# GLA log gates evaluated one iteration ahead in a hybrid-layer kernel on 8 Trainium2 cores

## The edit

The log-gate product of tile i moves into the main product of the same iteration (after its second eighth; the fifth in the first iteration), and writes bank b7 (bank 3 for the last tile). ScalarE evaluates the softplus of tile i+1 at the end of iteration i, behind the square root of the RG-LRU, under the table that is loaded there; two table loads per iteration are left of four. VectorE splits the gates of tile i+1 behind `b`, ahead of the scan. `suffix` follows the first gate product, ahead of `keys`. The running sum of gates is kept unsplit in a tile of its own, so that one addition per tile takes the place of two. On VectorE, the decayed keys and the input gate now follow the weight of the square root, and the convolution goes to the end of the iteration. After the loop the last tile's `zg`, `keys` and `suffix` stand behind q(0), and the rest is put in another order.

```diff
+        gs = at("gla_g_sum", D0 + 4 * QK, QK)
+        def z_bank(i):
+            return b7 if i < NPT - 1 else banks[:, 3]
...
             def zg(i):
...
-                else:
-                    pe.wait_ge(er_done, i)
-                mm(b6, glr[:, tokens(i)], wgs, start=True, stop=True).then_inc(zg_mm, 1)
+                elif i < NPT - 1:
+                    pe.wait_ge(kd_done, i)
+                else:
+                    pe.wait_ge(ti_done, KB - 2)
+                mm(z_bank(i), glr[:, tokens(i)], wgs, start=True, stop=True).then_inc(zg_mm, 1)
             def keys(i):
...
-                    pe.wait_ge(rt_done, 1)
-                else:
-                    pe.wait_ge(kd_done, i)
+                if i < NPT - 1:
+                    pe.wait_ge(g_done, i + 1)
+                pe.wait_ge(kd_done, i)
...
                 for k in range(KB):
                     rg_main(j, k)
-                    if k == 0 and j > 2:
-                        suffix(j - 3)
                     if k == 0 and j == 2:
                         token_sums()
+                    if k == (4 if j == 2 else 1):
+                        zg(j - 2)
                 gate(j - 2, 0)
-                zg(j - 2)
+                suffix(j - 2)
                 keys(j - 2)
                 gate(j - 2, 1)
...
             q(0)
-            suffix(NPT - 2)
+            pe.wait_ge(er_done, NPT - 1)
+            zg(NPT - 1)
+            keys(NPT - 1)
+            suffix(NPT - 1)
+            pe.wait_ge(g_done, NPT)
+            gate(KB - 2, 0)
             q(1)
-            keys(NPT - 1)
-            gate(KB - 2, 0)
-            zg(NPT - 1)
             q(2)
             gate(KB - 2, 1)
             q(3)
-            suffix(NPT - 1)
             key(0)
+            key(1)
             gate(KB - 1, 0)
-            key(1)
+            key(2)
             zown()
-            key(2)
             gate(KB - 1, 1)
             key(3)
...
# ScalarE, once before the loop (tile 0) and then at the end of each iteration
+            def log_gates(i):
+                act.wait_ge(zg_mm, i + 1)
+                act.wait_ge(gl_done, i)
+                if i > 0:
+                    act.wait_ge(gsum_done, 3 * i - 2)
+                a(tz, z_bank(i), ACT.Abs).then_inc(abs_done, 1)
+                act.wait_ge(abs_done, i + 1)
+                a(tz, tz, ACT.Exp, scale=-1.0).then_inc(expz_done, 1)
+                act.wait_ge(expz_done, i + 1)
+                a(tz, tz, ACT.Ln, bias=1.0).then_inc(lnz_done, 1)
+            log_gates(0)
...
             for j in range(2, KB + 2):
                 m, i = j - 2, j - 2
+                if j + 2 < KB:
+                    rg_hi(j + 2)
                 act.preload_act_table_set(TANH_EXP)
...
-                    a(tz, b6, ACT.Abs).then_inc(abs_done, 1)
-                    act.wait_ge(abs_done, i + 1)
-                    a(tz, tz, ACT.Exp, scale=-1.0).then_inc(expz_done, 1)
-                    act.preload_act_table_set(LN_EXP)
-                    act.wait_ge(expz_done, i + 1)
-                    a(tz, tz, ACT.Ln, bias=1.0).then_inc(lnz_done, 1)
-                    if j + 2 < KB:
-                        rg_hi(j + 2)
-                    if j == KB:
-                        q_copy(1)
-                    act.preload_act_table_set(TANH_EXP)
+                    act.wait_ge(R_mm, i + 1)
+                    act.wait_ge(kd_done, i)
+                    a(er, b6, ACT.Exp, scale=1.0 / 16).then_inc(er_done, 1)
...
# (th, av, rt of the RG-LRU now stand here, ahead of the tanh of the input gate)
...
                 a(th, th, ACT.Exp, scale=0.5).then_inc(mult_done, 1)
+                if i + 1 < NPT:
+                    log_gates(i + 1)
+                if j < KB:
+                    conv_start(j)
...
# VectorE
-                    dve.wait_ge(R_mm, i + 1)
-                    if i == 0:
-                        v.tensor_copy(gsh, gh.bitcast(F32)).then_inc(gsum_done, 1)
-                        v.tensor_copy(gsl, gl.bitcast(F32)).then_inc(gsum_done, 1)
-                    elif i < NPT - 1:
-                        v.tensor_tensor(tz, tz, gsh.bitcast(F32), ALU.add).then_inc(gsum_done, 1)
-                        dve.wait_ge(gsum_done, 4 * i - 1)
-                        v.tensor_tensor(tz, tz, gsl.bitcast(F32), ALU.add).then_inc(gsum_done, 1)
...
+                if i < NPT - 1:
+                    if i == 0:
+                        v.tensor_copy(gs, tz).then_inc(gsum_done, 1)
+                    else:
+                        v.tensor_tensor(gs, gs, tz, ALU.add).then_inc(gsum_done, 1)
                     dve.wait_ge(R_mm, i + 1)
+                    dve.wait_ge(gsum_done, 3 * i + 1)
+                    v.tensor_copy(gsh, gs).then_inc(gsum_done, 1)
+                    dve.wait_ge(gsum_done, 3 * i + 2)
+                    v.tensor_tensor(gsl, gs, gsh.bitcast(F32), ALU.subtract).then_inc(gsum_done, 1)
...
                 v.memset(av[:, C_S - 1:C_S], 0.0).then_inc(a_fixed, 1)
-                if j < KB:
-                    conv(j)
+                if i < NPT:
...
+                    v.scalar_tensor_tensor(blk(KD, t, QK), b7, rtok2[:, t:t + 1], er, ALU.mult, ALU.mult).then_inc(kd_done, 1)
+                if m < KB - 1:
+                    input_gate(m)
+                if KB - 2 <= m + 1 < KB:
+                    columns_split(m + 1)
...
                 v.tensor_copy(b[:, C_S - 1:C_S], par("h0", m)).then_inc(b_done, 1)
+                if i + 1 < NPT:
+                    log_gates(i + 1)
...
                 v.tensor_copy(o[:, W - 1:W], th[:, C_S:T]).then_inc(h_kept, 1)
+                if j < KB:
+                    conv(j)
```

More of the change, by code:

```diff
@@ L583, in suffix @@
             def suffix(i):
+                if i == 0:
+                    pe.wait_ge(der_done, 8)
                 pe.wait_ge(gl_done, i + 1)
@@ L588, in suffix @@
                 if i > 0:
-                    pe.wait_ge(gsum_done, 4 * i - 2)
+                    pe.wait_ge(gsum_done, 3 * i)
                     mm(b6, ones_r, gsh, start=False, stop=False)
@@ L1055, in _ @@
                 if i < NPT:
[L1056 to L1060, removed]
-                    a(tz, b6, ACT.Abs).then_inc(abs_done, 1)
-                    act.wait_ge(abs_done, i + 1)
-                    a(tz, tz, ACT.Exp, scale=-1.0).then_inc(expz_done, 1)
-                    act.preload_act_table_set(LN_EXP)
-                    act.wait_ge(expz_done, i + 1)
-                    a(tz, tz, ACT.Ln, bias=1.0).then_inc(lnz_done, 1)
-                    if j + 2 < KB:
-                        rg_hi(j + 2)
-                    if j == KB:
-                        q_copy(1)
-                    act.preload_act_table_set(TANH_EXP)
+                    act.wait_ge(R_mm, i + 1)
+                    act.wait_ge(kd_done, i)
+                    a(er, b6, ACT.Exp, scale=1.0 / 16).then_inc(er_done, 1)
+                if j == KB:
+                    q_copy(1)
+                act.wait_ge(tr_done, m + 1)
+                act.wait_ge(h_kept, 2 * m)
+                act.wait_ge(b_done, 2 * m)
+                a(th, rt, ACT.Tanh, scale=d(4, m), bias=d(4, m)).then_inc(th_done, 1)
+                a(av, rt, ACT.Exp, scale=d(2, m), bias=d(2, m)).then_inc(av_done, 1)
+                a(rt, rt, ACT.Exp, scale=d(3, m), bias=d(3, m)).then_inc(a2_done, 1)
+                if j == KB:
+                    q_copy(2)
                 if j == KB - 2:
@@ L1079, in _ @@
                     a(view3(it), bB, ACT.Tanh, scale=0.5, bias=d(1, m)).then_inc(ti_done, 1)
[L1080 to L1093, removed]
+                if m == KB - 2:
                     q_copy(3)
-                if j < KB:
-                    conv_start(j)
-                if m == KB - 2:
                     tokens_hi(0)
@@ L1391, in _, with log_gates @@
             token_factors()
+            low_rank_lo()
             wk_lo(2)
             conv(1)
-            low_rank_lo()
+            def log_gates(i):
+                dve.wait_ge(lnz_done, i + 1)
+                v.scalar_tensor_tensor(tz, z_bank(i), 0.0, tz, ALU.min, ALU.subtract).then_inc(g_done, 1)
+                dve.wait_ge(g_done, i + 1)
+                dve.wait_ge(R_mm, i)
+                v.tensor_copy(gh, tz).then_inc(gh_done, 1)
+                dve.wait_ge(gh_done, i + 1)
+                v.tensor_tensor(gl, tz, gh.bitcast(F32), ALU.subtract).then_inc(gl_done, 1)
+            log_gates(0)
             wk_lo(3)
@@ L1411, in _ @@
                     evacuate(j)
[L1412 to L1418, removed]
                 if j + 2 < KB:
@@ new lines, in _ @@
+                if i < NPT - 1:
+                    if i == 0:
+                        v.tensor_copy(gs, tz).then_inc(gsum_done, 1)
+                    else:
+                        v.tensor_tensor(gs, gs, tz, ALU.add).then_inc(gsum_done, 1)
+                    dve.wait_ge(R_mm, i + 1)
+                    dve.wait_ge(gsum_done, 3 * i + 1)
+                    v.tensor_copy(gsh, gs).then_inc(gsum_done, 1)
```

(13 more changed lines are left out.)

## The program it belongs to

```python
xn = _rmsnorm(x, p['norm1_g'])
z = jnp.einsum('btd,de->bte', xn, p['w_in'])
rg_x, rg_y, q, k, v, g_lr, g_out, m_a, m_b = jnp.split(z, split_points, axis=-1)

# RG-LRU
xc, new_rg_buf = _causal_dwconv(rg_x, rg_buf, p['rg_conv_w'], p['rg_conv_b'])
r = jax.nn.sigmoid(xc @ wa + ba)
i = jax.nn.sigmoid(xc @ wx + bx)
log_a = -RG_C * r * jax.nn.softplus(-lam)
a = jnp.exp(log_a)
b = jnp.sqrt(-jnp.expm1(2.0 * log_a)) * (i * xc)
h = scan(a, b)                      # h[t] = a[t] * h[t-1] + b[t]

# GLA
zg = jnp.einsum('btr,rk->btk', g_lr, p['gla_w_gate']) + p['gla_b_gate']
log_alpha = jax.nn.log_sigmoid(zg) / GLA_TAU
# state: sum over tokens s of k[s] * exp(sum of log_alpha of the tokens behind s) times v[s]
```

## Where the time went without the edit

| | |
|---|---|
| median of 3 runs | 552.22 us (550.02 to 571.22) |
| profiled execution, its own time | 550.47 us |
| span of its slowest core | 548.9 us (all cores 545.1 to 548.9) |
| TensorE matmul busy | 523.0 us, 95% |
| VectorE busy | 309.7 us, 56% |
| ScalarE busy | 267.5 us, 49% |
| chain that ended last | PE 67%, DVE 17%, issue 6%, ACT 5%, DMA 4% |
| TensorE, sum of all waits for VectorE's low half of the log gates | 5.1 us in 2 waits, the longest 3.1 |
| other TensorE waits of the loop and its end | rg_r 1.2, rg_ext 0.6 + 0.3, keys_x 1.4, weights by DMA up to 1.0 us |

### Its profile

One profiled execution on the slowest core, in us unless ns is written; L12 is line 12 of the kernel. 1 busy time (PEld: TensorE's weight loads), 2 busy tenths in 40 slices (PEclk: granted clock), 3 DMA queues, 4 the chain that ended last, 5 costly groups with the idle time before them and its releaser, 6 DMA issues.

```text
span 548.9 us, 10698 instructions; the slowest of 8 cores (545.1 to 548.9 us)
## 1 busy us (share of the span) xinstructions
PE 523.0 (95%) x3689; PEld 487.5 (89%) x3689; DVE 309.7 (56%) x562; ACT 267.5 (49%) x434; POOL 68.1 (12%) x75
## 2 busy tenths in 40 slices
PE   7999999997999979999999999999999999999992
PEld 6978999996998878878767999999999999999992
DVE  3999799999979889674324514011225555552011
ACT  4966588876779898542323213000135555552000
POOL 0282244054040241000000000000000000000000
PEclk9999999999899999999999999999999999999997
DMA  8913311010110379522243448999888999998873
GB/s 205 317 40 116 116 50 48 1 48 11 39 55 0 98 237 341 185 79 76 73 154 120 156 153 254 307 284 299 295 251 264 305 295 283 296 286 279 290 245 39
DMA packets 28132, 95.90 MB, mean 175 GB/s; under 512 B 3352, under 2 KB 5208, under 8 KB 28080
## 3 DMA queue, kind: packets, MB, share of 16 engines
q1 hardware_dynamic: 25392, 86.67, 50.3%
q0 software_dynamic: 2400, 7.94, 4.2%
q10 hardware_dynamic: 288, 0.61, 0.4%
HBM read 93.54 MB, written 1.71 MB: 174 GB/s over the span
## 4 chain that ended last, share of the span: by engine, by line
PE 67%; DVE 17%; issue 6%; ACT 5%; DMA 4%; DVEq 1%; SPq 0%; ACTq 0%
PE banks L692 39%; PE banks L522 6%; PE banks L524 6%; PE banks L523 6%; PE banks L814 3%; DMA w_raw<-in_w 3%; DVE rg_mult L1481 2%; DVE rg_xc L1319 2%; DVE rms_factor L1286 2%; DMA x_raw<-in_x 2%; DVE rg_mult L1449 1%; DVE x_tokens_lo L1406 1%; DVE gla_softplus L1440 1%; DVE rg_i_b L1476 1%; PE banks L837 1%
## 5 line engine op out<-in xcount | busy, mean ns | idle before, releaser
L692 PE MATMUL banks<-xn,w_raw 128*128 128x131 f32 x768 | 87.5, 275 | 0.5 <-DMA w_raw<-in_w 0.5
L692 PEld LDWEIGHTS banks<-xn,w_raw 128*128 128x128 f32 x768 | 86.9, 189 | 0.9 <-issue 0.8
L692 PE MATMUL banks<-xn_own,w_raw 128*128 128x131 f32 (+1 forms) x640 | 82.1, 278 | 1.5 <-DMA w_raw<-in_w 1.0
L692 PEld LDWEIGHTS banks<-xn_own,w_raw 128*128 128x128 f32 x640 | 78.2, 190 | 4.0 <-issue 2.6
L522 PE MATMUL banks<-x_hi,w_hi 128*128 128x348 f32 x192 | 64.2, 334 | 2.3 <-DVE x_lo L1268 1.6
L523 PE MATMUL banks<-x_lo,w_hi 128*128 128x348 f32 x192 | 63.4, 330 | 0.0
L524 PE MATMUL banks<-x_hi,w_lo 128*128 128x348 f32 x192 | 63.1, 329 | 0.0
L692 PE MATMUL banks<-ffn_act,w_raw 128*128 128x129 f32 x384 | 44.0, 274 | 0.0
L692 PEld LDWEIGHTS banks<-ffn_act,w_raw 128*128 128x128 f32 x384 | 43.5, 191 | 0.0
L522 PEld LDWEIGHTS banks<-x_hi,w_hi 128*128 128x128 f32 x192 | 37.3, 194 | 4.3 <-issue 3.9
L523 PEld LDWEIGHTS banks<-x_lo,w_hi 128*128 128x128 f32 x192 | 37.6, 196 | 0.2
(11 more groups left out here) (297 smaller groups left out, 1042.8 us busy)
## 6 DMA issues: line engine op xcount, KB each, us to landing
w_raw<-in_w SPq DMA_DIRECT2D x154, 512.0 KB, 5.5
x_raw<-in_x SPq DMA_DIRECT2D x7, 522.0 KB, 10.9
x_tokens<-in_x_tokens POOLq DMA_DIRECT2D x7, 512.0 KB, 7.5
rg_gate_weights<-in_rg_gates POOLq DMA_DIRECT2D x8, 128.0 KB, 2.8
w_raw<-in_w SPq DMA_DIRECT2D x2, 384.0 KB, 9.5
xn_own<-in_x_own ACTq DMA_DIRECT2D x1, 592.0 KB, 3.7
x_own<-in_x_own POOLq DMA_DIRECT2D x1, 592.0 KB, 6.7
x_raw<-in_x SPq DMA_DIRECT2D x3, 174.0 KB, 4.6
```

The source lines that it names most:

```text
L692: ins = mm(out, blk(raw[s], k, P), rhs(k), start=first and k == 0, stop=last and k == KB - 1)
```

## Forecast, written ahead of the run

The gain was taken as bounded by TensorE's lost time: 3.1 us idle, 1.6 us clock and 3.7 us idle, together 8.4 us. Less 3 us for new waits and DMA, 5.4 us from about 551.5 gave 546 us, range 540 to 553.

## Timing with the edit

Faster: a run takes 1.1% less time than it did.

| | before | after |
|---|---|---|
| median of the executions | 561.72 us (4, 550.02 to 571.86) | 545.6 us (4, 544.56 to 546.05) |
| profiled execution, its own time | 550.47 us | 544.56 us |
| span of its slowest core | 548.9 us | 543.0 us |
| TensorE / VectorE / ScalarE / GpSimd busy | 523.0 / 309.7 / 267.5 / 68.1 us | 520.7 / 303.2 / 249.5 / 73.9 us |

The ratio is 0.9891, with a 95% interval of 0.9872 to 0.9911. Two of the four executions of before (571 us) were disturbed, and the ratio leaves them out, so the gain is about 6 us and not the 16 us between the medians.

What follows compares the result with a forecast made beforehand.

Steps and rivals of the forecast that it cites:

- the lag of 1.8 us: In the loop, VectorE's iteration of 22.8 us falls about 1.8 us behind TensorE's 21.0 us each time until TensorE stops.
- 3.1 + 1.6 = 4.7 us: From 131 to 154 us, TensorE loses 3.1 us idle and another 1.6 us to the granted clock of 0.93.
- taking the table loads off the way makes VectorE wait less for ScalarE: Between gate product and square root, ScalarE's table loads go; VectorE waits less, its iteration expected near 21.5 to 22 us.
- saves VectorE one addition of 0.69 us: In each tile, VectorE does one addition less, 0.69 us, helping its iteration from 22.8 to near 21.5 to 22 us.
- 3.7 us idle after the loop: From 178 to 200 us, TensorE is idle for 3.7 us, counted in the 8.4 us that bound the gain.
- 3 us for new waits: Deducted 3 us: log-gate product waiting for decayed keys, last suffix close behind softplus, DMA delivering tokens and weights earlier after loop.
- The rival in the prediction: Ring of decayed keys, log-gate product, softplus, suffix: TensorE waits some 2 us in 6 iterations, about 556 us; no separate chance.

## Review

### Why the prediction came near in the sum and was wrong in its steps

**The main cause of the 6 us.** Before, an iteration of the loop took VectorE 22.8 us and TensorE 21.0 us. VectorE fell behind, until TensorE, between the first gate products of the fourth and the fifth block, waited 0.63 us for the scaled main product and 3.12 us for the low half of the log gates, and then ran for 3.3 us at a granted clock of 0.50, which cost about 1.5 us. From one gate product to the other it took 26.8 us instead of 21.0: 5.8 us lost in one place. In the changed kernel it is 21.4 us. The change pays 2.5 us back in the loop, so 3.3 us of the 6 are shown there; the rest fell behind the loop and is open (the account is below). Two different edits of the old kernel show that VectorE's load was behind it: with only one addition per tile less it took 0.9837 of the time before, and with only GpSimd's contending split cut to 8 of its 1044 columns 0.9855, both with TensorE busy for all of the window that had held the stall.

**The sum: near, and partly by luck.** 546 us was forecast from 551.5, a ratio of 0.990; 0.9891 was measured, with 545.6 us. That VectorE falls behind TensorE, and that most of the loss in the loop lies in one wait and the clock behind it, was read rightly from the trace; the lag of 1.8 us was that of one iteration, and the one before it took VectorE 22.1 us and not 22.8. But the terms missed in both directions. The stall was put at 3.1 + 1.6 = 4.7 us and cost 5.8, as a wait of 0.63 us lay ahead of the window that was read. The waits after the loop, 3.7 us in the sum, all stayed or were replaced, and that stretch gained 1.1 us otherwise. The price of 3 us, for new waits in the loop and behind it, was 2.5 us in the loop alone, and 1.4 us came from the rest of the layer, where no term stood. The errors cancel.

**The step "taking the table loads off the way makes VectorE wait less for ScalarE": wrong.** The old kernel without these 14 loads (ScalarE 18 us less busy) took 0.9992 of the time before, interval 0.9966 to 1.0017, with a wait of 3.13 us still there. The trace of the kernel before had said so: in the iteration from 107 to 130 us VectorE showed no wait for ScalarE, and without the loads that iteration still took 22.8 us. A saving on an engine that nobody waits for is no term of a sum.

**The step "saves VectorE one addition of 0.69 us": mis-sized.** In the old kernel it was worth 1.9 us per iteration (22.8 to 20.9 us), because VectorE's lag pushes more of its instructions beside GpSimd's split. The same holds for the stall: of 3.12 us, 2.55 were contention, a cast and a subtraction on VectorE that took 0.99 and 2.68 us beside GpSimd, and 0.43 and 0.69 elsewhere. With the simpler sum, VectorE's instructions beside GpSimd lost 2.5 us an iteration, against 3.9 with the two additions. The prediction took a busy time that included contention for work.

**The term "3.7 us idle after the loop": not won back.** Four waits there before, 0.33 + 1.20 + 1.98 + 1.02 = 4.5 us; three in the changed kernel, 1.60 for the last tile's log gates, 1.20 for GpSimd's split of gate weights and 1.78 for a weight by DMA, 4.6 us. The prediction had expected new waits for the last tile's log gates and for DMA, inside its 3 us; that they would use up the idle time that it counted as gain, it had not.

**The term "3 us for new waits": about the size, other places.** Three iterations of 21.4 instead of 21.0 us, and 1.2 us in the first one. Of these 1.2 us, 0.64 are a wait of the key product for its weights, which VectorE splits behind the log gates now put ahead of them; the other half stays open. The 0.4 us are a ring: TensorE's second gate product, GpSimd's cast behind it, an 8-element multiplication on VectorE that lasts as long as that cast (1.49 us, 0.17 alone), the decayed keys behind it, the log-gate product that waits for them, and the rest of the main product up to the next second gate product. With the log-gate product an eighth of the main product later the iterations fell to 21.0 us. The rival in the prediction had the wait of the log-gate product for the decayed keys, but closed its ring through softplus and suffix and priced it at 2 us per iteration; it cost 0.4. (Its sum, 12 us lost and 8.4 gained on 551.5, gives 555 us and not 556.)

**The account on the slowest core**, from the first gate product on (59.1 us before, 59.0 after). To the first gate product of the sixth block, 110.2 us before and 106.9 after: 3.3 us won, 5.3 where the stall had been and 2.0 lost ahead of it. These 3.3 us are steady: a second execution of the changed kernel also took 106.9 us. To the first product of keys and tokens, 154.2 and 149.9: 4.4 us in all. The 1.1 us more are not steady: for the stretch from the sixth block's gate product the kernel before took 44.0 us, and the two executions of the changed kernel 43.0 and 44.1. From there to the end 1.4 us more, of which 0.7 are a shorter wait for the keys that ScalarE writes (1.4 to 0.7 us). The same stretch took 334.1 and 332.6 us in the two executions of the changed kernel, and the spans of the eight cores lie 6 us apart in the first (537.0 to 543.0), so where the rest of the 6 us comes from, beyond the loop's 3.3, is open.

**What the change would be worth otherwise.** The least part of it, the running sum alone, took 0.9837 (0.9814 to 0.9860) of the time, the whole 0.9891 (0.9872 to 0.9911). Other executions of the changed kernel gave 0.9887 (0.9859 to 0.9916). In the loop the rest of the change costs more than it brings once the sum is simpler: from the first gate product to that of the sixth block TensorE took 104.4 us with the running sum alone, and 106.9 with the whole change. For the whole kernel that is likely, and not shown. With an addition put back on VectorE the changed kernel kept its gain (0.9885), so the running sum alone ends the stall, and so does the rest of the change without that saving; their gains do not add up. Which piece of the rest does it, the lead of the log gates or another order on VectorE, was not separated.

### What to carry to other kernels

Where two engines work in turn, compare their times per iteration: a difference of a few per cent is invisible for some iterations and then costs a wait, the clock behind it, and whatever the late engine now runs into. Before an edit is priced by an instruction's duration, look for instructions of one shape with different durations; the difference is contention or waiting, and an earlier start can be worth more than the instruction. And when a product is moved ahead into another engine's work, follow what it waits for all the way round: here one eighth of a main product decided whether the ring closed at 21.4 or 21.0 us.

### What the hardware showed beyond what I had expected

An instruction on VectorE that reads 8 elements per partition from each of two tiles took 1.49 us instead of 0.17 beside a cast on GpSimd, and ended within 0.05 us of it, though the profile has it start 0.38 us ahead. The Trainium skill, "SBUF — State Buffer", "Who interferes with whom", has the second to issue block fully; the 1.49 us agree with the full block, and the order of the two starts in the records does not. With the log-gate product later, the same instruction started 0.43 us ahead of the cast and took 0.17 us. So the start in a record need not be the moment at which the shared interface is taken; what held the instruction for the 0.38 us ahead of the cast no run shows. Such a block counts as busy time: VectorE was "busy" for 20.8 of 22 us (109 to 131 us) in the changed kernel, and an added 0.69 us lengthened its iteration by only 0.15.
